# Causal attention steps: filler spread over the steps, convolution and memory work placed later

## The chip, the cores and the metric

The kernel runs on one core of one Trainium2 chip. The core's engines each work through their own list of instructions: PE (TensorE, matrix products, whose operands are loaded by PEld), DVE (VectorE), ACT (ScalarE), POOL (GpSimd) and SP (SyncE, which here only issues loads). They wait for each other through semaphores. The metric is the device time of one execution in microseconds (us), less is better. Three runs of the kernel before gave 1738.46, 1740.9 and 1743.47 us; their median is 1740.9.

## The reference

Two transformer layers on 512 tokens of width 1024, in float32. What this change touches lies in the first: a causal attention with eight heads in two groups, a short convolution beside it, and a projection of a memory of 256 tokens.

```python
def first_block(x, mem, ...):
    u = rmsnorm(h, norm_mix_pre)
    proj = u @ w_in
    bg, cg, xin, q, kc, vc, ksl, vsl, kw, vw, gl = jnp.split(proj, cuts, axis=-1)
    y_conv = short_conv_mixer(bg, cg, xin, conv_w)     # bg * conv3(cg * xin)
    y_att = nsa_mixer(q, kc, vc, ksl, vsl, kw, vw, sigmoid(gl), ...)
    mixed = jnp.concatenate([rmsnorm(y_conv, norm_conv_out), rmsnorm(y_att, norm_attn_out)], axis=-1)
    h = h + rmsnorm(mixed @ w_out, norm_mix_post)
    mn = rmsnorm(mem, norm_mem)
    kx, vx = jnp.split(mn @ w_kv_x, 2, axis=-1)
    ...
```

With 512 keys, eight blocks of 64 and up to 16 selected, the selected branch and the window branch are both plain causal attention: two branches with the same masks.

## The kernel before

Every large product is computed in three passes of a reduced format: a weight chunk of up to 1 MB is loaded into `raw` (three slots), ACT casts it to `w_high` (`high`, line 945), POOL subtracts to get `w_low` (`low_parts`, line 801, four instructions of 512 columns a chunk), and PE adds high times high, high times low and low times high. A chunk's two 128-column tiles are cut into eight **pieces** each, one piece being three matmuls over one slice of 128 rows (`product` with `piece`, lines 2246 to 2248). Four chunks make the projections cg and xin (64 pieces over 512 tokens, the list `middle`), four more make kx, the memory's keys (64 pieces over 256 tokens, the list `late`).

The attention runs in **34 steps** (`for s in range(STEPS)` on each of PE, ACT, DVE and POOL). An item is one block of 128 queries, one branch and one head of each group; the query blocks come in the order 0, 3, 1, 2, so that steps 0 to 7 have 128 keys, 8 to 15 have 512, 16 to 23 have 256 and 24 to 31 have 384. In step s, in this order:

- PE multiplies queries by keys for item s into the banks `SB` (line 2484), then the step's pieces (`item_pieces(s)`), then turns the probabilities of item s-1 into the banks `TB`, one per group (`transpose_blocks`, line 2222), then multiplies the turned probabilities of item s-2 by the values (line 2511).
- DVE adds the mask and finds the extremum for both groups of item s (line 1752, the custom instruction that the order below calls ISA), then what else the step holds, then copies the second group's turned probabilities of item s-1 out of its bank to `probT` (line 1766). Every fourth step it also scales a finished branch (`branch_out`, line 1741).
- ACT takes the exponential of item s for both groups (line 1090), copies the first group's turned probabilities (line 1100), casts and copies for the pieces, and does what else the step holds.

PE's turning of a group waits for the copy of the item before out of the same bank; its scores wait for DVE's reductions of the step before.

Beside the attention the steps hold, before the change: the pieces of cg and xin, eight a step in steps 0 to 7, none in 8 to 12, and kx, three a step from step 13; one tile of the convolution on DVE in each of steps 5 to 8 (`conv`, lines 1676 to 1683), its square on ACT a step later; the memory's two halves turned on PE at the end of steps 9 and 10 (`turn`), with their gains and low parts on DVE (`ql`, lines 1534 and 1541) and their casts on ACT (`hi`, line 968) one step later; the sum of the convolution's squares on PE at the end of step 10 (128 matmuls of one column, line 2522), its root on ACT (two table loads), its spreading over the partitions by one matmul in step 11 (line 2527), and the scaled tiles on DVE in steps 12 and 13 (`conv_scaled`, line 1699), which go through the two slots of `qbuf`, cast by ACT and subtracted by POOL.

What stands in a step is set by a few constants (line 523):

```python
STAT_STEP, CONV_STEP, MEM_STEP, SUM_STEP, KX_STEP = 3, 5, 9, 10, 13
KX_N = [3] * 20 + [4]
```

## Time and profile before

| | us |
|---|---|
| median of three runs | 1740.9 |
| profiled execution, own time | 1742.11 |
| profiled execution, span | 1740.4 |
| PE busy | 1666.9 (96%) |
| PEld busy | 1325.8 (76%) |
| DVE busy | 632.5 (36%) |
| ACT busy | 666.8 (38%) |
| POOL busy | 733.4 (42%) |

The span runs from the first to the last instruction on the chip. The page cuts it into 40 slices of 43.5 us; of these two lines each digit is a share in tenths, 9 being 90% or more, and PEclk is the TensorE clock that was granted:

```profile
PE   7989899979999999999998999999999999999999
PEclk9999899999999999999999999999999999999999
```

A busy PE is not PE at its peak, since matmuls overlap and their ends are modelled; idle time of an engine that is not the bottleneck costs nothing. The steps run from 146 to 304 us.

### The profile page before, as it was taken

Reading aid. Unit: us, or ns where it says so; the run is one execution under the profiler, and the core shown is the slowest. Engines: PE = TensorE matmul, PEld = TensorE weight load, DVE = VectorE, ACT = ScalarE, POOL = GpSimd, SP = SyncE. Lnnn points to the kernel's source line nnn. Section 1 sums busy time; section 2 is a strip of 40 time slices with the busy share of each in tenths; the row PEclk is TensorE's granted clock in tenths of the full one; section 3 lists DMA queues with packets and bytes.
Section 4 is the critical chain, followed back from the end, with each engine's and each line's share of the span. In section 5 each row is a group of like instructions: output and inputs, shape, how many; then the busy total and the mean of one; then the engine's idle time right before and its main releaser. Section 6 shows DMA issues by size and latency. Waiting matters only on the chain. (4 is left out here: it accounts for less than half of the span.)

```text
span 1740.4 us, 22686 instructions
## 1 busy us (share of the span) xinstructions
PE 1666.9 (96%) x8699; PEld 1325.8 (76%) x8699; DVE 632.5 (36%) x1169; ACT 666.8 (38%) x1005; POOL 733.4 (42%) x639
## 2 busy tenths in 40 slices
PE   7989899979999999999998999999999999999999
PEld 5767668757668888878877787767778888888887
DVE  6432765272324111101137534454556331213131
ACT  4223567363344233231235534443554431313140
POOL 5223334463143443454443544323454354444443
PEclk9999899999999999999999999999999999999999
DMA  5243202232131433343231234222254323232321
GB/s 175 75 145 83 72 26 74 85 132 70 41 96 43 127 97 97 97 143 92 71 108 49 93 101 140 77 83 84 74 200 151 97 73 97 97 97 97 97 98 49
DMA packets 152876, 165.55 MB, mean 95 GB/s; under 512 B 11981, under 2 KB 114496, under 8 KB 152768
## 3 DMA queue, kind: packets, MB, share of 16 engines
q1 hardware_dynamic: 145152, 150.69, 27.1%
q10 hardware_dynamic: 7616, 13.41, 2.2%
q8 instruction: 69, 1.13, 0.3%
q14 instruction: 39, 0.32, 0.1%
HBM read 155.17 MB, written 9.30 MB: 94 GB/s over the span
## 5 line engine op out<-in xcount | busy, mean ns | idle before, releaser
L801 POOL TENSOR_TENSOR w_low<-raw,w_high 128x512 fp32r<-128x512 f32 x505 | 671.5, 1362 | 888.2 <-ACT w_high L945 887.8
L945 ACT CAST w_high<-raw 128x2048 fp32r<-128x2048 f32 (+1 forms) x128 | 241.2, 1884 | 255.6 <-PE bank L2329 242.3
L2334 PE MATMUL bank<-xT_high,w_high 128*128 128x512 f32 (+1 forms) x672 | 249.2, 376 | 0.0
L2335 PE MATMUL bank<-xT_low,w_high 128*128 128x512 f32 (+1 forms) x672 | 248.8, 375 | 0.0
L2325 PE MATMUL bank<-w_high,hid_high 128*128 128x512 f32 x432 | 172.0, 398 | 0.3 <-ACT w_high L945 0.3
L2326 PE MATMUL bank<-w_high,hid_low 128*128 128x512 f32 x432 | 171.8, 398 | 0.0
L2338 PE MATMUL bank<-xT_high,w_low 128*128 128x512 f32 (+1 forms) x672 | 156.6, 375 | 0.7 <-POOL w_low L801 0.7
L2246 PE MATMUL bank<-xT_high,w_high 128*128 128x512 f32 (+1 forms) x360 | 152.4, 423 | 3.7 <-DVE xT_low L1541 3.2
L2335 PEld LDWEIGHTS bank<-xT_low,w_high 128*128 128x128 f32 x672 | 127.3, 189 | 22.4
L2334 PEld LDWEIGHTS bank<-xT_high,w_high 128*128 128x128 f32 x672 | 127.2, 189 | 22.4
L2248 PE MATMUL bank<-xT_high,w_low 128*128 128x512 f32 (+1 forms) x360 | 142.6, 396 | 0.0
L2247 PE MATMUL bank<-xT_low,w_high 128*128 128x512 f32 (+1 forms) x360 | 142.0, 394 | 0.0
L2338 PEld LDWEIGHTS bank<-xT_high,w_low 128*128 128x128 f32 x672 | 121.0, 189 | 23.6 <-POOL w_low L801 1.3
L2329 PE MATMUL bank<-w_low,hid_high 128*128 128x512 f32 x432 | 120.4, 399 | 1.7 <-POOL w_low L801 1.7
L2325 PE MATMUL bank<-w_high,xT_high 128*128 128x512 f32 x256 | 102.3, 400 | 3.5 <-DVE xT_low L1541 3.5
L2326 PE MATMUL bank<-w_high,xT_low 128*128 128x512 f32 x256 | 100.8, 394 | 0.0
L2329 PEld LDWEIGHTS bank<-w_low,hid_high 128*128 128x128 f32 x432 | 82.0, 190 | 22.3 <-POOL w_low L801 2.4
L2325 PEld LDWEIGHTS bank<-w_high,hid_high 128*128 128x128 f32 x432 | 81.6, 189 | 20.4 <-ACT w_high L945 0.7
L2326 PEld LDWEIGHTS bank<-w_high,hid_low 128*128 128x128 f32 x432 | 81.7, 189 | 19.8
L2198 DVE TENSOR_TENSOR h<-h,bank 128x512 f32<-128x512 f32 x40 | 27.5, 688 | 172.9 <-PE bank L2329 172.8
L2246 PEld LDWEIGHTS bank<-xT_high,w_high 128*128 128x128 f32 (+1 forms) x360 | 67.9, 189 | 27.8 <-issue 9.0
L1902 DVE TENSOR_TENSOR qbuf<-silu,bank 128x512 f32<-128x512 f32 x22 | 15.1, 688 | 187.8 <-PE bank L2338 187.8
(427 smaller groups left out, 2542.9 us busy)
## 6 DMA issues: line engine op xcount, KB each, us to landing
raw<-in_w_in SPq DMA_DIRECT2D x33, 1024.0 KB, 5.0
raw<-in_w_down SPq DMA_DIRECT2D x26, 1024.0 KB, 5.0
raw<-in_w_gate_up SPq DMA_DIRECT2D x44, 512.0 KB, 5.0
raw<-in_w_up SPq DMA_DIRECT2D x16, 1024.0 KB, 5.2
raw<-in_w_kv_x SPq DMA_DIRECT2D x8, 1024.0 KB, 5.2
raw<-in_w_out SPq DMA_DIRECT2D x8, 1024.0 KB, 5.0
gate_dram<-qbuf ACTq DMA_DIRECT2D x20, 256.0 KB, 2.0
sg<-gate_dram ACTq DMA_DIRECT2D x6, 768.0 KB, 5.3
```

The costliest lines, as they stand in the source:

```text
L801: ins = pool.tensor_tensor(low[:, cs], full[:, cs], high[:, cs], ALU.subtract)
L945: own.tell(act.copy(split_slot(c, wh), split_slot(c, raw)), wh_done)
L2198: own.tell(dve.tensor_tensor(y, y, src[:, :], ALU.add), dense_v)
L2246: pe.matmul(ps, ah, bh, start=first, stop=False)
L2247: pe.matmul(ps, ah, bl, start=False, stop=False)
L2248: return pe.matmul(ps, al, bh, start=False, stop=last)
L2325: pe.matmul(ps[:, :], xh[:, k, js], ch[:, q, :], start=first and q == 0, stop=False)
L2326: pe.matmul(ps[:, :], xl[:, k, js], ch[:, q, :], start=False, stop=False)
L2329: mm = pe.matmul(ps[:, :], xh[:, k, js], cl[:, q, :], start=False, stop=last and q == len(ks) - 1)
L2334: pe.matmul(ps[:, t0:t1], ch[:, k, cs], xh[:, k, t0:t1], start=q == 0, stop=False)
L2335: pe.matmul(ps[:, t0:t1], ch[:, k, cs], xl[:, k, t0:t1], start=False, stop=False)
L2338: mm = pe.matmul(ps[:, t0:t1], cl[:, k, cs], xh[:, k, t0:t1], start=False, stop=q == len(ks) - 1)
```

## The change

The pieces of cg and xin are spread over steps 0 to 12, five each and four in the last; the pieces of kx begin in step 18, four each. Steps 13 to 17 hold no pieces. The four convolution tiles stand in steps 8, 10, 12 and 13, the memory's turns in steps 14 and 16, the sum of squares in step 19, where it now comes ahead of the step's pieces, the spreading in step 20, the scaling in steps 21 and 22. The scaled tiles are written over `yconv` itself and not into `qbuf`, so that DVE no longer waits for POOL there. `kxT`, which lay over `yconv`, is now written while `yconv` is still read, so `kxT` and `vx` swap their places. Two of the squares of attention rows move from steps 20 and 21 to 23 and 24.

```diff
--- before.py
+++ after.py
@@ -333,7 +333,7 @@
                   at("blocks_v", 20448, [P, CMP // 2, GROUPS * NCMP]))
         prob = at("prob", 16448, [P, 2, 2, S])
         probT = at("probT", 24640, [P, 2, 2, ST, P])
-        kxT, vx = at("kxT", 69696, [P, KT, MEM]), at("vx", 61504, [P, MT, D])
+        kxT, vx = at("kxT", 61504, [P, KT, MEM]), at("vx", 69696, [P, MT, D])
         qT = at("qT", 32832, [P, PER_GROUP, S])
         kT = at("kT", 41024, [P, 2, S])
         kvn = at("kvn", 45120, [P, ST, S])
@@ -520,8 +520,12 @@
         def pieces(*names):
             return [(c, k, q) for name in names for c in G[name].chunks for k in range(2) for q in range(8)]
         early, middle, late = pieces("bg"), pieces("cg", "xin"), pieces("kx")
-        STAT_STEP, CONV_STEP, MEM_STEP, SUM_STEP, KX_STEP = 3, 5, 9, 10, 13
-        KX_N = [3] * 20 + [4]
+        STAT_STEP, KX_STEP, SUM_STEP = 3, 18, 19
+        MID_N = [5] * 12 + [4]
+        CONV_STEPS, MEM_STEPS = (8, 10, 12, 13), (14, 16)
+        KX_N = [4] * 16
+        assert sum(MID_N) == len(middle) and len(MID_N) <= KX_STEP
+        assert all(sum(MID_N[:CONV_STEPS[ct]]) >= 32 + 8 * ct + 8 for ct in range(4))
         assert sum(KX_N) == len(late) and KX_STEP + len(KX_N) == 2 * ST * PER_GROUP + 2
 
         def cmp_pieces(c):
@@ -531,7 +535,8 @@
         def item_pieces(s):
 
             if s < KX_STEP:
-                return middle[8 * s:8 * s + 8]
+                o = sum(MID_N[:s])
+                return middle[o:o + sum(MID_N[s:s + 1])]
             o = sum(KX_N[:s - KX_STEP])
             return late[o:o + KX_N[s - KX_STEP]]
 
@@ -821,7 +826,7 @@
                 if SUM_STEP + 2 <= s < SUM_STEP + 4:
                     for ct in range(2 * (s - SUM_STEP - 2), 2 * (s - SUM_STEP - 2) + 2):
                         pool.wait_ge(conv_hi, ct + 1)
-                        own.tell(pool.tensor_tensor(xTl[:, ct, :], qbuf[:, ct % 2, :], xTh[:, ct, :].bitcast(F32),
+                        own.tell(pool.tensor_tensor(xTl[:, ct, :], yconv[:, ct, :], xTh[:, ct, :].bitcast(F32),
                                                     ALU.subtract), conv_lo)
                 ph = branch_step(s)
                 if ph is not None:
@@ -1064,7 +1069,7 @@
                 group_used(act, "xin")
                 for ct in (first, first + 1):
                     act.wait_ge(conv_q, ct + 1)
-                    own.tell(act.copy(xTh[:, ct, :], qbuf[:, ct % 2, :]), conv_hi)
+                    own.tell(act.copy(xTh[:, ct, :], yconv[:, ct, :]), conv_hi)
 
 
             for c in range(ST):
@@ -1100,8 +1105,8 @@
                     own.tell(act.copy(probT[:, i % 2, 0, 0:k, :],
                                       TB[0][:, 0:k * P].rearrange("p (k q) -> p k q", k=k)), pt_a)
                 pieces_out(item_pieces(s))
-                if CONV_STEP + 1 <= s < CONV_STEP + 5:
-                    conv_square(s - CONV_STEP - 1)
+                if s - 1 in CONV_STEPS:
+                    conv_square(CONV_STEPS.index(s - 1))
                 if s == STAT_STEP:
                     act.wait_ge(mem_in, 16)
                     stat(("mem", 0), mem_nat[:, 0, :], D)
@@ -1110,10 +1115,10 @@
                     conv_root()
                 if SUM_STEP + 2 <= s < SUM_STEP + 4:
                     conv_high(2 * (s - SUM_STEP - 2))
-                if MEM_STEP + 1 <= s < MEM_STEP + 3:
-                    hi(ntile["mem", s - MEM_STEP - 1])
-                if s in (20, 21, 29):
-                    att_square((20, 21, 29).index(s))
+                if s - 1 in MEM_STEPS:
+                    hi(ntile["mem", MEM_STEPS.index(s - 1)])
+                if s in (23, 24, 29):
+                    att_square((23, 24, 29).index(s))
                 if s == len(ITEMS):
                     k = STATS.index(("att", ATT_ORDER[0]))
                     own.tell(act.activation(rms[:, k:k + 3], rms[:, k:k + 3], ACT.Sqrt, bias=eps_col[:, 0:1],
@@ -1693,10 +1698,8 @@
 
                 dve.wait_ge(conv_bc, 1)
                 for ct in (first, first + 1):
-                    if ct >= 2:
-                        dve.wait_ge(conv_lo, ct - 1)
                     g = gcol[:, COL["norm_conv_out"] + ct:COL["norm_conv_out"] + ct + 1]
-                    own.tell(dve.scalar_tensor_tensor(out=qbuf[:, ct % 2, :], in0=yconv[:, ct, :], scalar=g,
+                    own.tell(dve.scalar_tensor_tensor(out=yconv[:, ct, :], in0=yconv[:, ct, :], scalar=g,
                                                       in1=bank[3][:, :], op0=ALU.mult, op1=ALU.mult), conv_q)
 
 
@@ -1753,8 +1756,8 @@
                             out=prob[:, s % 2, g, 0:n], in0=SB[g][:, 0:n], in1=causal[:, 512 - n:512],
                             scale=-HD ** -0.5, scalar=3e38, op0=ALU.add, op1=ALU.min, accum_out=small[:, o:o + 1]),
                             s_taken)
-                if CONV_STEP <= s < CONV_STEP + 4:
-                    conv(s - CONV_STEP)
+                if s in CONV_STEPS:
+                    conv(CONV_STEPS.index(s))
                 if SUM_STEP + 2 <= s < SUM_STEP + 4:
                     conv_scaled(2 * (s - SUM_STEP - 2))
                 if 1 <= s <= len(ITEMS):
@@ -1772,8 +1775,8 @@
                     xn("mem", 1, D)
                 if s == SUM_STEP + 1:
                     conv_inverse()
-                if MEM_STEP + 1 <= s < MEM_STEP + 3:
-                    ql("mem", s - MEM_STEP - 1)
+                if s - 1 in MEM_STEPS:
+                    ql("mem", MEM_STEPS.index(s - 1))
             first, second, third, last = ATT_ORDER
             xn("att", first, 512)
             own.link(branch_out(2 * ST - 1))
@@ -2483,6 +2486,16 @@
                         ps = slice(HD * g, HD * g + HD)
                         pe.matmul(SB[g][:, 0:n], qT[ps, t, qt * P:(qt + 1) * P], kT[ps, br, 0:n],
                                   start=True, stop=True).then_inc(s_done, 1)
+                if s == SUM_STEP:
+                    pe.wait_ge(conv_sq, 4)
+                    pe.wait_ge(o_taken, 4)
+                    for j in range(ST):
+                        for ct in range(4):
+                            for qs in QUARTERS:
+                                o = (ct % 2) * S + j * P + qs.start
+                                mm = pe.matmul(bank[3][qs, j:j + 1], stage[:, ct // 2, o:o + 32], ones[:, 0:1],
+                                               start=ct == 0, stop=ct == 3)
+                    mm.then_inc(conv_ss, 1)
                 if s == KX_STEP:
                     low_all("mem")
                 x_pieces(item_pieces(s))
@@ -2502,7 +2515,7 @@
                     ph = i // PER_GROUP
                     if i % PER_GROUP == 0 and ph >= 2:
                         pe.wait_ge(o_taken, ph - 1)
-                        if s == SUM_STEP + 4:
+                        if s == SUM_STEP + 3:
                             pe.wait_ge(conv_q, 4)
                     for g in range(GROUPS):
                         o = (PER_GROUP * g + t) * HD
@@ -2512,21 +2525,11 @@
                                                kvn[:, k, 256 * br + P + HD * g:256 * br + P + HD * g + HD],
                                                start=k == 0, stop=k == qt)
                     mm.then_inc(pv_done, 1)
-                if s == SUM_STEP:
-                    pe.wait_ge(conv_sq, 4)
-                    pe.wait_ge(o_taken, 2)
-                    for j in range(ST):
-                        for ct in range(4):
-                            for qs in QUARTERS:
-                                o = (ct % 2) * S + j * P + qs.start
-                                mm = pe.matmul(bank[3][qs, j:j + 1], stage[:, ct // 2, o:o + 32], ones[:, 0:1],
-                                               start=ct == 0, stop=ct == 3)
-                    mm.then_inc(conv_ss, 1)
                 if s == SUM_STEP + 1:
                     pe.wait_ge(conv_inv, 1)
                     pe.matmul(bank[3][:, :], ones[:, :], cdiag[:, :, :], start=True, stop=True).then_inc(conv_bc, 1)
-                if MEM_STEP <= s < MEM_STEP + 2:
-                    turn("mem", s - MEM_STEP)
+                if s in MEM_STEPS:
+                    turn("mem", MEM_STEPS.index(s))
 
             pe.wait_ge(conv_lo, 4)
             for i, c in enumerate(G["out"].chunks):
```

On DVE in step 13, before: the reductions of both groups, two scaled convolution tiles, then the copy of item 12's turned probabilities out of bank 5.

```order
L1752 ISA prob_57,small<-bank6,share 128x512
L1752 ISA small 128x1
L1752 ISA prob_57,small<-bank7,share 128x512
L1752 ISA small 128x1
L1699 SCALAR_TENSOR_TENSOR qbuf<-y_conv_68,gcol,bank3 128x512 x2
L1766 COPY probT_58<-bank5 128x512
```

The same step after; `zT`, `bgT` and `y_conv` are the convolution's operands and result:

```order
L1755 ISA prob_57,small<-bank6,share 128x512
L1755 ISA small 128x1
L1755 ISA prob_57,small<-bank7,share 128x512
L1755 ISA small 128x1
L1681 TENSOR_TENSOR zT_51<-zT_51,bank1 128x512
L1683 TENSOR_SCALAR qbuf<-zT_51,gcol 128x512
L1685 SCALAR_TENSOR_TENSOR qbuf<-zT_51,gcol,qbuf 128x512 x2
L1688 TENSOR_TENSOR y_conv_68<-qbuf,bgT_52 128x512
L1769 COPY probT_58<-bank5 128x512
```

Between the reductions and the copy, five instructions of the convolution's fourth tile stand in place of two products.

On PE, before, from the memory's first turn (end of step 9) to the scores of step 11; `mem_nat` is the memory, `stage` holds the convolution's squares, `prob` and `probT` the probabilities, `kvn` the values:

```order
L2222 MATMUL bank0<-ident,mem_nat_71 128x128 x4
L2222 MATMUL bank1<-ident,mem_nat_71 128x128 x4
L2484 MATMUL bank6<-kT_62,qT_61 128x512
L2484 MATMUL bank7<-kT_62,qT_61 128x512
L2222 MATMUL bank4<-ident,prob_57 128x128 x4
L2222 MATMUL bank5<-ident,prob_57 128x128 x4
L2511 MATMUL bank2<-kvn_63,probT_58 64x64 x16
L2522 MATMUL bank3<-ones,stage 32x1 x64
L2222 MATMUL bank0<-ident,mem_nat_71 128x128 x4
L2222 MATMUL bank1<-ident,mem_nat_71 128x128 x4
L2484 MATMUL bank6<-kT_62,qT_61 128x512
L2484 MATMUL bank7<-kT_62,qT_61 128x512
```

After, from the memory's second turn (end of step 16) to the first piece of kx (step 18), whose operands `memT_high` and `memT_low` are that turned memory:

```order
L2225 MATMUL bank0<-ident,mem_nat_71 128x128 x4
L2225 MATMUL bank1<-ident,mem_nat_71 128x128 x4
L2487 MATMUL bank6<-kT_62,qT_61 128x256
L2487 MATMUL bank7<-kT_62,qT_61 128x256
L2225 MATMUL bank4<-ident,prob_57 128x128 x2
L2225 MATMUL bank5<-ident,prob_57 128x128 x2
L2524 MATMUL bank3<-kvn_63,probT_58 64x64 x16
L2487 MATMUL bank6<-kT_62,qT_61 128x256
L2487 MATMUL bank7<-kT_62,qT_61 128x256
L2249 MATMUL bank0<-memT_high_53,w_high 128x256
L2250 MATMUL bank0<-memT_low_54,w_high 128x256
L2251 MATMUL bank0<-memT_high_53,w_low 128x256
```

One step, not two, now lies between the second turn and the first product that reads it, and no piece stands in that step. The sum of squares after, in step 19, with what precedes it on PE from the turning in step 18:

```order
L2225 MATMUL bank4<-ident,prob_57 128x128 x2
L2225 MATMUL bank5<-ident,prob_57 128x128 x2
L2524 MATMUL bank2<-kvn_63,probT_58 64x64 x8
L2487 MATMUL bank6<-kT_62,qT_61 128x256
L2487 MATMUL bank7<-kT_62,qT_61 128x256
L2496 MATMUL bank3<-ones,stage 32x1 x64
```

The 64 products (two instructions each on the chip) moved from between two blocks of values and memory to behind the scores of 256 keys.

## Rows read from the trace of the kernel before

**Rows 1.** Windows, steps 8 to 12 and 13 to 33; columns in the row above:

```profile
core 0: us, PE busy (x) PEld busy (x) DVE busy (x) ACT busy (x) POOL busy (x), PEclk, DMA share, GB/s
198.88:232.69 33.81, 25.64 (x316) 15.96 (x312) 23.65 (x46) 16.79 (x34) 3.85 (x3) 0.75 0.11 32
232.69:304.33 71.64, 71.55 (x860) 57.19 (x860) 42.19 (x119) 53.67 (x126) 31.55 (x25) 1.00 0.18 60
```

**Rows 2.** Timeline of PE, step 2: start, duration, engine, line, operation:

```profile
159.13 0.50 PE L2246 MATMUL bank<-xT_high,w_high 128*128 128x512 f32 x1
...
164.71 0.38 PE L2222 MATMUL bank<-ident,prob 128*128 128x128 f32 x2
```

**Rows 3.** Timeline of PE, steps 8 to 10, rows with idle before them:

```profile
202.55 0.45 PE L2222 MATMUL bank<-ident,prob 128*128 128x128 f32 x1 [2.28 <-DVE probT L1766]
...
216.88 1.17 PE L2522 MATMUL bank<-ones,stage 128*32 128x1 f32 x120 [1.57 <-DVE share L1741]
...
220.40 0.29 PE L2522 MATMUL bank<-ones,stage 128*32 128x1 f32 x8 [2.36 <-issue]
```

**Rows 4.** Timeline of PE, step 14, 512 keys:

```profile
236.98 1.13 PE L2484 MATMUL bank<-kT,qT 64*128 64x512 f32 x4
...
238.03 0.38 PE L2246 MATMUL bank<-memT_high,w_high 128*128 128x256 f32 x1
...
239.22 1.04 PE L2222 MATMUL bank<-ident,prob 128*128 128x128 f32 x8
240.18 1.15 PE L2511 MATMUL bank<-kvn,probT 128*64 128x64 f32 x32
241.26 1.13 PE L2484 MATMUL bank<-kT,qT 64*128 64x512 f32 x4
```

**Rows 5.** Timeline of PE, steps 18 and 19, 256 keys:

```profile
254.92 0.60 PE L2222 MATMUL bank<-ident,prob 128*128 128x128 f32 x4
255.45 0.69 PE L2511 MATMUL bank<-kvn,probT 128*64 128x64 f32 x16
256.06 0.70 PE L2484 MATMUL bank<-kT,qT 64*128 64x256 f32 x4
256.69 0.38 PE L2246 MATMUL bank<-memT_high,w_high 128*128 128x256 f32 x1
```

**Rows 6.** Windows, five stretches around idles of PE (columns as in rows 1):

```profile
202.50:212.80 10.30, 9.12 (x41) 5.21 (x41) 7.08 (x15) 5.37 (x12) 0.00 (x0) 0.50 0.22 75
219.60:226.40 6.80, 6.00 (x28) 3.85 (x27) 2.78 (x6) 3.78 (x7) 0.00 (x0) 0.50 0.01 2
316.80:319.80 3.00, 0.64 (x6) 0.39 (x4) 1.83 (x3) 1.47 (x2) 0.00 (x0) 1.00 0.00 0
923.50:926.10 2.60, 0.21 (x1) 0.00 (x0) 2.47 (x4) 1.73 (x4) 0.00 (x0) 1.00 0.01 3
926.10:929.60 3.50, 3.08 (x14) 3.09 (x15) 2.50 (x4) 2.97 (x6) 0.94 (x1) 0.51 0.02 5
```

**Rows 7.** Timeline, a convolution tile in step 8; last, products and POOL's split in step 7:

```profile
203.90 0.69 DVE L1676 TENSOR_TENSOR zT<-zT,bank 128x512 f32<-128x512 f32 x1
...
205.15 1.54 DVE L1680 SCALAR_TENSOR_TENSOR qbuf<-zT,gcol,qbuf 128x512 f32<-128x512 f32 x2
...
207.44 0.29 DVE L1766 COPY probT<-bank 128x128 f32<-128x128 f32 x1
...
197.06 3.35 DVE L1680 SCALAR_TENSOR_TENSOR qbuf<-zT,gcol,qbuf 128x512 f32<-128x512 f32 x2
...
194.19 5.67 POOL L801 TENSOR_TENSOR w_low<-raw,w_high 128x512 fp32r<-128x512 f32 x4 [6.43 <-ACT w_high L945]
```

**Rows 8.** Timeline of DVE, 512 keys: first of two reductions, copy:

```profile
239.32 0.69 DVE L1752 CUSTOM_DVE_ANT_0 prob<-bank,share 128x512 f32<-128x512 f32 x1
...
240.79 0.69 DVE L1766 COPY probT<-bank 128x512 f32<-128x512 f32 x1
```

**Rows 9.** Timeline of DVE, second half of the memory:

```profile
228.25 1.42 DVE L1534 TENSOR_TENSOR qbuf<-bank,gcol 128x512 f32<-128x512 f32 x2
...
229.75 1.42 DVE L1541 TENSOR_TENSOR memT_low<-qbuf,memT_high 128x512 fp32r<-128x512 f32 x2
```

## The prediction

> **What bounds the kernel now.** I read the page first: PE is busy for 96% of the span, so only a stretch in which PE stands idle or runs at the lower of its two clocks can give time back. The slices of the page show one such stretch around 200 to 230 us, inside the 34 attention steps. The view by windows then cuts it out: from the scores of step 8 to those of step 13 it lasts 33.81 us, PE is busy for 25.64 of them, and the mean granted clock is 0.75 [rows 1]. The steps behind it, 13 to 33, with three kx pieces each, have PE busy for 71.55 of 71.64 us at full clock: there nothing but PE's own work counts. The timeline names what PE waited for in steps 8 to 12: a copy of the probabilities on DVE (2.28 us), a product on DVE (1.57), and 2.36 that follow no wait at all, in the middle of 128 tiny matmuls [rows 3].
>
> What this stretch loses: 33.81 - 25.64 = 8.2 us idle. Within it the clock fell twice to 1.2 GHz, for 10.3 and 6.8 us, with PE busy for 9.1 and 6.0 of them [rows 6]; the same work at 2.4 GHz takes half, so 7.6 us more are lost. In all: 15.7 us. A change that only moves the same PE work can win no more than that, 0.9% of the time.
>
> **The change, part by part.** No instruction is added or removed on PE, the order shows them moved; so the new time is the old one, less 15.7, plus what the new order loses.
>
> Filler in steps 0 to 12: five pieces instead of eight and then none. Eight pieces took 164.71 - 159.13 = 5.58 us [rows 2], so five take about 3.5. A step of 512 keys is scores 1.05, turning 0.96, values 1.08 [rows 4], 3.09 us together, with filler 6.6. DVE needs in such a step 1.47 for its two reductions and 0.69 for its copy [rows 8], and 3.54 for a convolution tile [rows 7]: 5.7, under 6.6. So the convolutions in steps 8, 10 and 12 are covered, and the idle and the fall of the clock that steps 8 to 10 had go. Beside POOL's split of a chunk DVE's products are slow: two took 3.35 us in step 7 and 1.54 in step 8 without it [rows 7]. The split of the first kx chunk now falls into step 10, where a tile at twice the time (7.1) would end DVE's copy at 1.05 + 1.47 + 7.1 + 0.69 = 10.3 after the step's begin; PE wants it at 1.05 + 3.5 + 0.96 + 1.08 + 1.05 + 3.5 + 0.48 = 11.6. Covered, so I cost these steps at nothing (0 to 1).
>
> Step 13 has the fourth convolution tile and no filler. Count from its scores. DVE: scores end 1.05, reductions 2.52, convolution 6.06, copy of item 12 at 6.75. PE: scores 1.05, turning 2.01, values 3.09, scores of step 14 at 4.14, first half of the turning 4.62; the second half overwrites what DVE is still copying and waits until 6.75. **2.1 us**. Bounds: nothing, if the convolution's start is early, and 2.5 if ACT's copy comes late too. Queued behind this wait are the values, the turning of the memory and the scores of step 15, on which DVE and ACT both depend, so nothing makes it up.
>
> Steps 14 to 17 have no filler either, and now the two turns of the memory. Per half, ACT gets two casts and DVE 2.9 us of products and differences [rows 9]. DVE then has 1.47 + 0.69 + 2.9 = 5.1 in a step of 3.1, but a light step behind it, and ACT's exponentials queue behind its casts. PE loses nothing if the two-step chain absorbs it and at most the 2.0 by which DVE is over at each turn; I take 0.75 at each, **1.5** (0 to 4).
>
> Step 18: PE waits for the whole memory before its first kx piece, and the second half was turned only in step 16. From the scores of step 17 (256 keys: scores 0.63, turning 0.53, values of the last 512-key item 1.08 [rows 4, 5]) PE is ready at 0.63 + 0.53 + 1.08 + 0.63 = 2.87. DVE can begin its copy at 1.16, 0.69 at most, then 2.9 for the memory: 4.8. **1.9 us** (1 to 2.5). Before, the same wait lay two steps behind the turn and cost nothing [rows 1].
>
> Step 19: the 128 tiny matmuls now wait for DVE's fourth branch product; PE has values and scores (0.61 + 0.63) beside DVE's copy and product (about 0.5 and 0.7, a little more for two small ones): **0.5** (0 to the 1.6 of before). The idle of 2.36 behind 120 of them is not explained by a semaphore, and I keep it: **2.4** (0 to 2.8).
> By the Trainium skill, "Runtime: NRT & Kernel Launch", section "Instruction fetch mechanics", instructions arrive in blocks and the cost of crossing a block is "mostly hidden"; the row's 2.36 us disagree if they are such a crossing. By that rule the sum would be 2.4 less, since a burst that lies otherwise in its block pays nothing.
>
> Steps 20 and 22: the spread of the scale waits for reciprocal and product on DVE behind a copy, about 0.9, and the values of step 22 for four scaled tiles instead of two steps' grace, about 0.8: **1.7** (0.7 to 2.5). The filler of 1.6 us covers the rest.
>
> Scaling in place: DVE loses its wait on POOL; PE was never waiting for it [rows 1], so nothing. kx pieces, four a step instead of three: the same PE work, in steps that are PE's own. POOL's and SP's queues: the split of the first chunk behind the steps is asked for in step 30 instead of 29, three steps ahead of its use; no DMA issue changes its place among SP's. Nothing.
>
> Sum of waits: 2.1 + 1.5 + 1.9 + 0.5 + 2.4 + 1.7 = 10.1. Their bounds add up to 1.7 and 16.9. None of them holds the time in which one engine's end reaches the next engine, and a late step makes the next one late, so I go above their sum, to 11.6 us.
>
> **The clock** is the last term. An idle of about 2 us let it fall in two cases (2.28 at 202.55 [rows 3], where the first slow stretch begins; PE busy 0.21 of 2.6 us before 926 [rows 6]) and did not in a third (busy 0.64 of 3.0, clock 1.00 throughout [rows 6]). The shortest fall shown lasted 3.5 us with PE busy 3.1 of them at half speed [rows 6], a loss of 1.75. The new order has three places of the kind: step 14, step 18, and the burst of step 19. The burst's idles of 1.57 and 2.36 stand before and at the head of the second slow stretch [rows 3, 6]. I take the burst surely and the others at two in three: 2.33 x 1.75 = 4.1 us.
>
> New loss 11.6 + 4.1 = 15.7, old loss 15.7: **no change**. The profiled execution took 1742.1 (span 1740.4), 1.2 above the median of the runs shown, so the same sum gives 1740.9; I say 1741. The change moves the hole from steps 8 to 12 to steps 13 to 20 and halves its waits on DVE, but lays it where the steps are PE's, so that each slow stretch counts in full.
>
> **Rivals.**
> *Faster.* The waits of steps 13 to 18 don't appear, for the convolution in step 13 runs ahead of need and the memory is ready in time; PE stays busy and the clock falls only at the burst. Left: 0.5 + 2.4 + 1.7 + 1.75 = 6.3, so 9.4 less: 1731.5. For it: steps of 512 keys without filler ran at PE's pace as soon as DVE had no convolution. Against: step 13 has one.
> *The burst's idle depends on where the burst stands in PE's stream of instructions*, and goes with the move: 2.4 less, 1738.5. For it: the row names no one who was waited for. Against: the same 120 matmuls run at the same rate in any place. The Trainium skill, "Runtime: NRT & Kernel Launch", speaks for it. The time stays within no change.
> *Slower.* After each of the three waits the steps without filler can't keep PE busy, and the slow clock lasts as it does now, 17.1 us in two falls [rows 6], 8.5 each. In PE's own steps that costs 4.2 a fall: 11.6 + 12.7 = 24.3 against 15.7, 8.6 more: 1749.5. It decides from the point where a second fall lasts over 5 us. For it: falls of that length stand in this very stretch. Against: from step 18 PE has filler, and in [rows 6] a busy PE got its clock back at once.
> That the change doesn't do what it says is excluded for the order of work; but the filler is even only over 0 to 12 and 18 to 33, and steps 13 to 17 get none.
>
> **How the numbers follow.** My forecast 0.55, the burst's idle gone 0.17, faster 0.14, slower 0.14. About 0.3%, 5.2 us, is what a measurement of this kernel can tell from no change. The first two cases lie within it: 0.72; faster 0.14, slower 0.14. The range leaves out the outer part of both outer cases and holds the bounds of the waits in the middle: 1735.5 to 1747.5.
>
> **What would show it.** Right: a PE idle of about 2 us before the second half of a turning in step 14, ended by DVE's copy; one of about 2 before the first kx piece, ended by the memory's low part; an idle without a releaser in or just behind the 128 matmuls; no idle in steps 8 to 12; clock 0.5 once to three times between 215 and 255 us. Wrong: PE busy and the clock full from step 8 to 18 (then it is faster), or a clock of 0.5 for over 15 us (slower), or an idle in steps 8 to 12 with the filler there.

## The result and the profile after

The changed kernel took 1737.74 us in the median of 20 runs (1735.39 to 1740.31), the kernel before 1740.51 beside it: a ratio of 0.9986, 95% interval 0.998 to 0.9992. That is 2.5 us or 0.14% less by the ratio, faster than what scatter explains, though within the 0.3% that the prediction had called no change. The forecast was 1741. All ratios here are of executions in the chip's usual state; one of e15's eleven, at 3184 us, was not in it and is left out.

The page of the changed kernel: busy time by engine, then the slices.

```profile
PE 1665.4 (96%) x8699; PEld 1326.1 (76%) x8699; DVE 627.9 (36%) x1169; ACT 666.6 (38%) x1005; POOL 731.5 (42%) x639
...
PE   7989989979989999999998999999999999999999
...
PEclk9999989999999999999999999999999999999999
```

PE did the same 8699 matmuls. The fifth slice of PE's row, 174 to 217 us, rose from 8 to 9 and the sixth, to 261 us, fell from 9 to 8: the hole lies later. Of PEclk, too, the fifth rose from 8 to 9 and the sixth fell from 9 to 8. This execution took 1740.31 us, the longest of the 20. The 34 steps, from the first scores to the first product behind them, by windows (columns as in [rows 1]), the kernel before and then the changed one:

```profile
146.29:304.33 158.04, 149.79 (x1458) 114.80 (x1458) 89.01 (x222) 96.36 (x214) 56.22 (x43) 0.95 0.21 64
```

```profile
147.97:304.27 156.30, 147.73 (x1458) 114.83 (x1458) 85.24 (x222) 96.32 (x214) 55.16 (x43) 0.97 0.20 60
```

The steps became 1.74 us shorter. To read the two rows one more number is needed, PE's busy time in them at full clock: it is 143.22, from a kernel below whose clock in the steps was 1.00. So the kernel before lost 158.04 - 149.79 = 8.25 us idle and 149.79 - 143.22 = 6.57 to the slow clock; the changed one 8.57 idle and 4.51 to the clock. **The idle time did not fall at all. What fell is the slow clock.** Of the idle before, 2.36 were the burst's [rows 3], so the other waits grew by 2.7 us.

The waits of the changed kernel, timeline of PE (the last bracket is the idle before the row and what ended it):

```profile
175.15 0.42 PE L2225 MATMUL bank<-ident,prob 128*128 128x128 f32 x2 [0.78 <-ACT probT L1105]
...
220.26 0.63 PE L2225 MATMUL bank<-ident,prob 128*128 128x128 f32 x4 [0.27 <-ACT probT L1105]
222.89 0.63 PE L2225 MATMUL bank<-ident,prob 128*128 128x128 f32 x4 [2.00 <-DVE probT L1769]
223.44 1.97 PE L2524 MATMUL bank<-kvn,probT 128*64 128x64 f32 x32
225.35 1.82 PE L2225 MATMUL bank<-ident,mem_nat 128*128 128x128 f32 x8
...
231.66 1.06 PE L2225 MATMUL bank<-ident,prob 128*128 128x128 f32 x8 [0.69 <-ACT probT L1105]
...
236.24 0.63 PE L2225 MATMUL bank<-ident,prob 128*128 128x128 f32 x4 [0.78 <-ACT probT L1105]
...
240.39 0.48 PE L2249 MATMUL bank<-memT_high,w_high 128*128 128x256 f32 x1 [1.81 <-DVE memT_low L1546]
...
245.90 1.24 PE L2496 MATMUL bank<-ones,stage 128*32 128x1 f32 x128 [0.58 <-DVE share L1744]
...
249.41 0.58 PE L2251 MATMUL bank<-memT_high,w_low 128*128 128x256 f32 x1
...
255.68 1.13 PE L2530 MATMUL bank<-conv_scale,ones 128*128 128x512 f32 x2 [0.90 <-DVE conv_scale L1694]
...
263.58 0.63 PE L2524 MATMUL bank<-kvn,probT 128*64 128x64 f32 x14 [0.76 <-DVE y_conv L1702]
```

Against [rows 3]: the idles of steps 8 to 10 are gone, new ones of 2.00 and 1.81 stand in steps 14 and 18, and the burst runs in one piece, x128 in 1.24 us, where before it stopped for 2.36 behind x120. After the idle of 2.00 the values take 1.97 us instead of 1.15 [rows 4], which is the slow clock. The three slow stretches of this execution, by windows:

```profile
223.45:226.85 3.40, 3.40 (x40) 3.28 (x40) 2.48 (x8) 2.85 (x6) 0.61 (x1) 0.50 0.00 0
240.55:243.95 3.40, 3.40 (x16) 3.12 (x16) 0.68 (x4) 1.43 (x5) 0.00 (x0) 0.50 0.00 0
247.35:250.75 3.40, 3.40 (x16) 2.95 (x15) 0.00 (x0) 0.45 (x3) 3.40 (x4) 0.50 0.00 0
```

One stands behind the wait of step 14, one behind that of step 18, one behind the burst; before, two stretches lasted 10.3 and 6.8 us [rows 6]. The timed executions bear this out. Beside each other on one chip (e11 below), 11 executions of the changed kernel had a mean granted clock of 0.988 in the median and 34 of the kernel before 0.986; those with the same clock took about the same time, at 0.988 for instance 1738.5 and 1738.1 us in the mean.

### The profile page after: what moved, and what is told of

Read it like the earlier page. It is cut to its first block and busy times, and to the rows that moved or that the text cites. A ratio compares the mean times of both kernels' runs of the same rounds, so it can differ in the third digit from the quotient of the medians.

```text
span 1738.6 us, 22685 instructions
## 1 busy us (share of the span) xinstructions
PE 1665.4 (96%) x8699; PEld 1326.1 (76%) x8699; DVE 627.9 (36%) x1169; ACT 666.6 (38%) x1005; POOL 731.5 (42%) x639
## 3 DMA queue, kind: packets, MB, share of 16 engines
q8 instruction: 69, 1.13, 0.3%
## 5 line engine op out<-in xcount | busy, mean ns | idle before, releaser
L2249 PEld LDWEIGHTS bank<-xT_high,w_high 128*128 128x128 f32 (+1 forms) x360 | 68.4, 190 | 31.7 <-issue 12.8
```

The costliest lines, as they stand in the source:

```text
L2249: pe.matmul(ps, ah, bh, start=first, stop=False)
```

## The experiments

Ratios are to the kernel before, timed beside each. Two questions were asked: why the burst's idle went, and whether the new waits count.

### Where the burst lies in PE's stream (e1, e2, e5)

The page has this row for both kernels, the queue that loads PE's instructions (packets, MB, share):

```profile
q8 instruction: 69, 1.13, 0.3%
```

1.13 MB in 69 packets is 16.4 KB each, and PE's 2 x 8699 matmuls and loads and 335 other instructions in 69 packets are 257 each: an estimate from these of 256 instructions a block. Counted in PE's list, the burst begins at instruction 2001 before and at 2732 after. A window counts a packet whole where the packet begins, so it shows as 82 GB/s in a window of 0.2 us with no other transfer; the window's DMA share times 16 engines times 0.2 us is how long it took. The kernel before and the changed one:

```profile
217.60:217.80 0.20, 0.20 (x44) 0.20 (x37) 0.20 (x1) 0.19 (x2) 0.20 (x1) 1.00 0.37 82
```

```profile
247.00:247.20 0.20, 0.20 (x17) 0.18 (x8) 0.00 (x0) 0.20 (x1) 0.20 (x1) 1.00 0.29 82
```

The first began 0.8 us behind the burst's start and took 1.2 (0.37 x 16 x 0.2), so it ended 1.5 ahead of the end of the idle [rows 3]. The second began 1.1 behind the start and took 0.9, so it ended 1.4 ahead of the product at 249.41, which follows its predecessor 0.06 us later than the others do. So both kernels have a late fetch; in the second, pieces at half clock covered it. Three kernels only shift the stream, by products put into PE's first long idle:

```diff
             pe.transpose(SB[1][:, 0:8], rows_in[0:8, :], ident[0:8, 0:8]).then_inc(vec_tr, 1)
+            for _ in range(N):
+                pe.matmul(bank[3][0:32, 0:1], ident[:, 0:32], ident[:, 0:1], start=True, stop=True)
```

**e1**, the changed kernel, N = 9. Expected: 

> The changed kernel with nine small matrix products of one column (18 in the trace, 36 instructions with their loads) put into PE's first long idle, 5 us in which it waits for the first rows. Nothing else changes but the place of all later instructions in PE's stream. Theory A (the idle of 2.36 us that the burst of 128 tiny matmuls had before the change is a late fetch of instructions, and whether it shows depends only on where the burst stands in the stream; its absence is most of the gain): 36 instructions further on the burst stands about as it stood before the change, so an idle of about 2.3 us without a releaser comes back behind about 120 of the 128, and the time is 2.4 us above the changed kernel's, a ratio to the kernel before of about 1.000. Theory B (the idle went because of what now stands around the burst, filler behind it and a shorter wait ahead of it; the gain is from the waits and the clock): no such idle, ratio 0.9986 as for the change.

Measured: 0.9984 (0.9972 to 0.9995), and no idle. The timeline of PE and the window with the packet:

```profile
245.78 1.24 PE L2498 MATMUL bank<-ones,stage 128*32 128x1 f32 x128 [0.58 <-DVE share L1744]
```

```profile
242.20:242.40 0.20, 0.20 (x3) 0.20 (x2) 0.00 (x0) 0.00 (x0) 0.00 (x0) 0.50 0.42 82
```

The packet began 3.5 us ahead of the burst's start and took 1.3. So the place alone, as theory A had it, does not bring the idle; what differs is that the fetch came ahead of the burst.

**e2**, the kernel before, N = 32. Expected: 

> The kernel before with 32 small matrix products of one column (64 in the trace, 128 instructions with their loads) put into PE's first long idle; nothing else changes. Theory A (late fetch, decided by the burst's place in the stream): the idle of 2.36 us behind 120 of the 128 tiny matmuls is gone, the time is about 2.4 us less, a ratio of 0.9986, as much as the whole change gave. Theory B (the idle belongs to what stands around the burst): it stays at 2.36 and the ratio is 1.000.

Measured: the idle is gone, as A said, but the ratio is 0.9993 (0.9984 to 1.0002), not 0.9986, though the interval does not exclude that. PE's wait for the spread of the scale grew from 0.69 to 1.49 us: something takes the place of a part of the idle (e16 below).

**e5**, the changed kernel, N = 5, so that a block begins two instructions behind the burst's first, after its wait. Expected: 

> The changed kernel with five small products of one column (20 instructions with their loads) in PE's first long idle. The two kernels with a gap of 0.69 and 0.98 us behind the burst (the fourth tile behind the copy; the memory in steps 13 and 15) had it 278 instructions behind the burst's first one, and the kernel before had its 2.36 us 240 behind it; the two places lie 769 instructions apart in the stream, three times 256 and one. In each the gap ended 3.4 to 3.7 us after the burst's start. Theory A (the next 256 instructions are asked for when PE's sequencer comes to the block ahead, here only once the burst's wait is over, and they need 3.5 us): with 20 instructions more ahead the gap stands 258 behind the burst's first instruction, at the second matmul of the first piece, and has its full size, 3.5 less the 1.2 of the burst, 2.2 to 2.4 us; the time is about 2 us above the changed kernel's, a ratio of 0.9995 to 1.0. Theory B (the idle of before came from what stood around the burst): no gap, 0.9986.

Measured: timeline of PE, and the window with the packet.

```profile
243.18 1.23 PE L2498 MATMUL bank<-ones,stage 128*32 128x1 f32 x128 [0.41 <-DVE share L1744]
244.34 0.39 PE L2249 MATMUL bank<-memT_high,w_high 128*128 128x256 f32 x1
246.98 0.58 PE L2250 MATMUL bank<-memT_low,w_high 128*128 128x256 f32 x1 [2.25 <-issue]
```

```profile
244.10:244.30 0.20, 0.20 (x36) 0.20 (x26) 0.00 (x0) 0.17 (x3) 0.20 (x1) 1.00 0.43 82
```

The idle came back at the very instruction that the count gave, the second matmul of the first piece, and ended 3.80 us behind the burst's start, 1.5 behind the end of a packet that began 0.9 behind that start and took 1.4. Nothing around the burst had changed, so what stands around it (B) is not the cause. The time was 1.0017 (1.0009 to 1.0026): 0.0031 or 5.4 us above the changed kernel, more than the idle's 2.25. The rest goes with the clock: executions of e5 and of the changed kernel (with e11) that had the same mean clock lie 2.2 us apart at 0.989 (1739.8 and 1737.6) and 3.1 at 0.987 (1742.6 and 1739.4), but the median clock is 0.986 in e5 and 0.988 in the other. In this trace the slow stretch behind the burst lasted 6.8 us (245.1 to 251.9) instead of 3.4.

### What the idle is worth in the old order (e12 to e16)

**e12**, the kernel before with the scaling in place alone.

```diff
-        kxT, vx = at("kxT", 69696, [P, KT, MEM]), at("vx", 61504, [P, MT, D])
+        kxT, vx = at("kxT", 61504, [P, KT, MEM]), at("vx", 69696, [P, MT, D])
...
-                    if ct >= 2:
-                        dve.wait_ge(conv_lo, ct - 1)
-                    own.tell(dve.scalar_tensor_tensor(out=qbuf[:, ct % 2, :], in0=yconv[:, ct, :], scalar=g,
+                    own.tell(dve.scalar_tensor_tensor(out=yconv[:, ct, :], in0=yconv[:, ct, :], scalar=g,
```

Expected: 

> The kernel before with the scaling in place alone (and kxT and vx in each other's places, as in the change). Theory A (in the old order three kx pieces a step stand over DVE's scaling and PE never waits for it): nothing, ratio 1.000, the 2.36 us behind 120 of the tiny matmuls stay. Theory B (the wait on POOL hid something): 1 us less, 0.9994.

Measured: 1.0001 (0.9992 to 1.0009), as A said. But the idle, which should have stayed, was not there. The window with its packet, and PE's timeline:

```profile
215.60:215.80 0.20, 0.20 (x12) 0.20 (x8) 0.20 (x1) 0.17 (x2) 0.00 (x0) 1.00 0.42 82
```

```profile
217.52 1.24 PE L2520 MATMUL bank<-ones,stage 128*32 128x1 f32 x128 [1.58 <-DVE share L1739]
...
226.02 1.12 PE L2525 MATMUL bank<-conv_scale,ones 128*128 128x512 f32 x2 [3.07 <-DVE conv_scale L1689]
```

The packet began 1.8 us ahead of the burst and took 1.3, and PE waited 3.07 for the spread. PE's list of instructions is that of the kernel before.

That left open whether the kernel before has its idle always. **e13** and **e14**, the kernel before, unchanged. Expected: 

> The kernel before itself, one more profiled execution. Theory A (the gap is a property of the place, so every execution has it): 2.36 us behind 120 of the 128 tiny matmuls. Theory B (the place is on the edge, 15 instructions of the new block stand ahead of the burst's wait, and it depends on the execution whether the fetch is asked for before the wait or behind it): the fetch lands either about 2 us ahead of the burst and there is no gap, with the wait for DVE's spread of the scale 1.5 to 3.1 us instead of 0.69, or 0.7 us behind its start and the gap is there.

 And: 

> As the run before it, a third execution of the kernel before: gap by theory A, one or the other by theory B.

Measured: both have it, 2.36 and 2.13 us, with the packet beginning 0.8 and 0.9 us behind the burst's start. Timeline of PE of the first:

```profile
217.52 1.17 PE L2522 MATMUL bank<-ones,stage 128*32 128x1 f32 x120 [1.57 <-DVE share L1741]
221.04 0.29 PE L2522 MATMUL bank<-ones,stage 128*32 128x1 f32 x8 [2.36 <-issue]
...
228.91 1.13 PE L2527 MATMUL bank<-conv_scale,ones 128*128 128x512 f32 x2 [0.59 <-DVE conv_scale L1689]
```

Three executions of three, as A said, but e12 has the same list without the idle, so the place alone does not settle it. Why e12's packet began earlier is not explained.

**e15**, the kernel before with N = 60, a block begins one instruction behind the burst's first. Expected: 

> The kernel before with 60 small products of one column (240 instructions with their loads) in PE's first long idle, so that a block of 256 begins one instruction behind the burst's start, behind its wait. The gap of 2.2 to 2.4 us must come, behind the whole burst, 257 instructions from its start, ahead of the memory's turn. Theory A (the kernel before has the gap in every execution): same time as the kernel before, 1.000. Theory B (it has it in some only): slower than the kernel before, 1.0005 to 1.0015.

**e16**, N = 32 again, beside it. Expected: 

> The kernel before shifted by 128 instructions, in which the gap did not come (0.9993 at its first timing), beside the last on the same chip. Theory A: 0.9985 to 0.9993, 1.5 to 2.9 us under the one with the gap, and that is what the gap was worth in the old order. Theory B: 1.000 to 0.9993, nearer to the kernel before than the one with the gap is.

Measured: e15 1.0009 (1.0 to 1.0018), which fits both, with the idle where it was counted to fall, behind the whole burst:

```profile
215.85 1.23 PE L2524 MATMUL bank<-ones,stage 128*32 128x1 f32 x128 [1.58 <-DVE share L1741]
219.43 1.97 PE L2222 MATMUL bank<-ident,mem_nat 128*128 128x128 f32 x8 [2.35 <-issue]
...
227.03 1.13 PE L2529 MATMUL bank<-conv_scale,ones 128*128 128x512 f32 x2 [0.70 <-DVE conv_scale L1689]
...
231.45 1.13 PE L2486 MATMUL bank<-kT,qT 64*128 64x512 f32 x4
```

e16 1.0001 (0.9992 to 1.001), nearer to B, without it:

```profile
220.78 1.24 PE L2524 MATMUL bank<-ones,stage 128*32 128x1 f32 x128 [1.57 <-DVE share L1741]
...
229.28 1.13 PE L2529 MATMUL bank<-conv_scale,ones 128*128 128x512 f32 x2 [3.07 <-DVE conv_scale L1689]
230.34 1.75 PE L2486 MATMUL bank<-kT,qT 64*128 64x512 f32 x4
...
235.08 1.13 PE L2486 MATMUL bank<-kT,qT 64*128 64x512 f32 x4
```

The last row of each is the scores of step 13. From the burst's end to the spread pass 229.28 - 222.02 = 7.26 us (7.26 in e12, too): ACT's root and table load, its two casts of the memory, then on DVE the memory's low part, two reductions, a copy, the reciprocal and the product. PE's own work, the memory's turning, scores, turning and values, fills 4.2 of them at full clock, and 3.07 are waited. With the idle PE came out of the burst at half clock, DVE's reductions waited for its scores, and PE in turn waited only 0.70.

So in the old order the shorter wait hides a part of the idle, but not the whole: the spread begins 11.2 us behind the burst's start in e15 (11.4 in the kernel before) and 8.5 in e16, e12 and e2. In e16 and e12 half of the 2.7 is lost again, as the clock falls behind the wait of 3.07 (the next scores take 1.75 us and not 1.13). The scores of step 13 come 15.6 us behind the burst's start in e15, 15.8 in the kernel before, 14.3 in e16 and e12, and 12.9 in e2. By the traces the idle is thus worth 1.3 to 2.9 us there, 0.08 to 0.17%. The times can't tell this from nothing: one kernel gave 0.9993 (e2) and 1.0001 (e16). In the new order the spread waits 0.90 in each kernel, with the idle (e5) or without, since the product it waits for comes behind DVE's copy in that step; there the idle counts in full (from the burst's start to the spread, 12.8 us in e5 and 9.6 in e1).

### The waits of steps 13 to 18 (e3, e4, e6, e7)

**e3**, the fourth tile behind the copy.

```diff
-                if s in CONV_STEPS:
+                if s in CONV_STEPS[:3]:
                     conv(CONV_STEPS.index(s))
...
                     own.tell(dve.tensor_copy(probT[:, i % 2, 1, 0:k, :],
                                              TB[1][:, 0:k * P].rearrange("p (k q) -> p k q", k=k)), pt_v)
+                if s == CONV_STEPS[3]:
+                    conv(3)
```

Expected: 

> The changed kernel with DVE's fourth convolution tile behind, not ahead of, its copy of the turned probabilities in step 13. Theory A (every wait in the steps without filler counts in full, and an idle of 2 us pulls the clock down): the wait of 2.00 us in step 14 goes, PE's scores of step 15 then wait about 0.5 us for DVE's reductions, and the scores of step 15 stand 2.3 to 2.9 us earlier, the first of the three slow stretches is gone; about 2.3 us less than the changed kernel, a ratio of about 0.9973. Theory B (DVE has more work in steps 13 to 17 than PE, so the wait only moves): the idles of PE between step 13 and the first kx piece sum up to the same 5.6 us, ratio 0.9986.

Measured: 0.9965 (0.9952 to 0.9977), the lowest of all. Timeline of PE, and the window of all steps:

```profile
222.15 1.13 PE L2489 MATMUL bank<-kT,qT 64*128 64x512 f32 x4 [0.84 <-DVE small L1755]
223.88 1.06 PE L2227 MATMUL bank<-ident,prob 128*128 128x128 f32 x8 [0.60 <-ACT probT L1105]
...
243.38 0.39 PE L2253 MATMUL bank<-memT_high,w_low 128*128 128x256 f32 x1 [0.69 <-issue]
```

```profile
145.80:297.62 151.82, 143.22 (x1459) 110.69 (x1459) 85.28 (x223) 96.39 (x214) 55.25 (x43) 1.00 0.21 62
```

The 2.00 became 0.84 and 0.60, and PE's waits in steps 13 to 18 sum up to 4.88 us against 5.55: 0.67 less, where A had 1.5 less and B nothing. The idle of all steps stayed, 151.82 - 143.22 = 8.60 against 8.57, as the late fetch took 0.69. The time is A's, and in this trace it came from the clock, which did not fall once. The row at 243.38 is the late fetch again, 278 instructions behind the burst's first as in the changed kernel, now without a slow clock over it; e4, e6 and e8 have 0.98, 0.78 and 0.77 at that instruction.

The other three move the memory's turns: e4 to steps 13 and 15, e7 the same with the tile of e3, e6 to 14 and 15 with it.

```diff
-        CONV_STEPS, MEM_STEPS = (8, 10, 12, 13), (14, 16)
+        CONV_STEPS, MEM_STEPS = (8, 10, 12, 13), (13, 15)
```

**e4**, expected: 

> The changed kernel with the memory's two turns in steps 13 and 15 instead of 14 and 16. Theory A (waits count one by one): the first turn (1.1 us of PE) falls into the time in which PE waits for DVE in step 14, and the wait of 1.81 us for the memory's low part ahead of the first kx piece goes with the slow stretch behind it; 2 to 4 us less than the changed kernel, a ratio of 0.9963 to 0.9975. Theory B (DVE bounds the steps without filler): DVE's 2.9 us of memory work now come ahead of step 15's reductions, the waits move to steps 15 to 17 with the same sum of about 5.6 us, ratio 0.9986.

Measured: 0.9974 (0.9963 to 0.9984). The 1.81 went and the 2.00 became 1.28, and 1.41 and 0.67 before scores (DVE's reductions) and 1.03 and 0.34 before turnings (ACT's copies) came; the steps' idle is 8.73. B on the waits, A's time: one slow stretch is left of three.

**e6**, expected: 

> The changed kernel with the fourth convolution tile behind the copy in step 13 and the memory's turns in steps 14 and 15. Theory A (each wait counts): against the kernel with the tile behind the copy alone (0.9965) the wait of 1.81 us ahead of the first kx piece goes for the most part, and DVE's 2.9 us of memory work, now in step 16 instead of 17, costs up to 1 us there; 1 to 2 us less, a ratio of about 0.9957. Theory B (DVE has 2.2 us of its own work a step and PE 3.1, and 9.3 us of convolution and memory on top: whatever the order, PE waits about 4.9 us in these steps): 0.9965.

Measured: 0.9973 (0.9962 to 0.9984). The 1.81 became 1.02 in step 15 and 1.34 in step 18. No gain over e3: B.

**e7**, expected: 

> The changed kernel with the fourth tile behind the copy and the memory's turns in steps 13 and 15. The first turn writes the bank that the fourth tile's first product empties, and that product now comes a copy later, so PE waits up to 1 us at the end of step 13. Theory A: the 1.81 ahead of the first kx piece goes, 1 us comes in step 13; ratio about 0.996. Theory B (PE waits about 4.9 us in these steps in any order): 0.9965.

Measured: 0.9994 (0.9985 to 1.0003), worse than either theory. The waits are 0.46 for the bank, 0.47, 1.42 and 1.34 before scores, 0.60 and 1.03 before turnings: moved, as B said, and more of them. Its profiled steps took 153.22 us, under the changed kernel's, so its median is not explained by the trace.

### Scaling in place in the new order, and the rest (e8 to e11)

**e8**, the changed kernel with the scaled tiles through qbuf again (the lines of e12's second part turned round, and the operands of ACT's and POOL's line with them). Expected: 

> The changed kernel with the in-place scaling undone: the scaled tiles go through the two slots of qbuf again, and DVE's third and fourth wait for POOL's first and second difference. Theory A (scaling in place was worth nothing, as the prediction had it): the wait of 0.76 us of the values in step 22 stays below 1, ratio 0.9986. Theory B (with the tiles in steps 21 and 22 and PE's values behind them it matters): POOL's two differences of 1.4 us each come ahead of DVE's third tile, the wait grows to 1.5 to 2.5 us, ratio 0.999 to 0.9996.

Measured: 1.0003 (0.9995 to 1.0012), B. Timelines of DVE and of PE:

```profile
259.20 0.75 DVE L1704 SCALAR_TENSOR_TENSOR qbuf<-y_conv,gcol,bank 128x512 f32<-128x512 f32 x1 [0.56 <-POOL xT_low L829]
260.52 0.75 DVE L1704 SCALAR_TENSOR_TENSOR qbuf<-y_conv,gcol,bank 128x512 f32<-128x512 f32 x1 [0.57 <-POOL xT_low L829]
```

```profile
261.42 0.69 PE L2526 MATMUL bank<-kvn,probT 128*64 128x64 f32 x16 [1.82 <-DVE qbuf L1704]
```

Two waits of 0.56 and 0.57 for POOL on DVE make PE's 0.76 into 1.82, and a slow stretch begins at 263.2. In the old order the scaling in place is worth nothing: e12 and e16, both without the burst's idle, take the same 14.3 us from the burst to the scores of step 13. In the new order it is worth about as much as the whole change, 0.0017 against 0.0014.

**e9** and **e10**, e3 and e6 with N = 32. Expected: 

> The changed kernel with the fourth tile behind the copy in step 13, and 32 small products of one column (128 instructions with their loads) in PE's first long idle, so that no block of 256 instructions begins within 100 of the burst's start. Theory A (the gap is a fetch that comes late when a block begins at the burst): the 0.69 us without a releaser behind the burst go, the other waits stay; 0.7 us less than with the tile alone (0.9965), ratio about 0.996. Theory B (a gap of this kind follows the burst wherever it stands): it stays at 0.7, 0.9965.

 And: 

> The same with the memory's turns in steps 14 and 15. Theory A (each wait counts): the gap of 0.78 behind the burst goes, ratio 0.7 us under that without the shift (0.9973), about 0.997, and no better than the tile alone with the shift, since the waits of steps 13 to 18 summed up to 4.1 and 4.9 us in the two and DVE bounds both. Theory B: the gap stays.

Measured: the fetch's idle is gone in both, as A said; the ratios are 0.9983 (0.9973 to 0.9993) and 0.9979 (0.997 to 0.9987), not under those of e3 and e6. The profiled steps, 151.77 and 150.42 us, are no longer than theirs. So e3 beats both kernels in its own comparison, but how much of its 0.9965 would stay is not settled.

**e11**, the changed kernel again. Expected: 

> The changed kernel itself, beside the others on the same chip: 0.9986, the waits at 2.0, 1.8 and 0.6 us as before, no idle without a releaser over 0.1 us as long as PE is at half clock behind the burst, and 0.7 to 1.0 us at the twelfth product of the first pieces if the clock is full there.

Measured: 0.9987 (0.9978 to 0.9996). The waits are the same to 0.01 us, but the clock is not: it did not fall behind the 2.00 nor behind the 1.81, and once for 6.8 us behind the burst, from 243.0. The idle of 0.50 at half clock was not expected; the clock had fallen only 1.0 us behind the burst's end. Timeline of PE:

```profile
220.87 0.63 PE L2225 MATMUL bank<-ident,prob 128*128 128x128 f32 x4 [2.00 <-DVE probT L1769]
...
222.51 1.09 PE L2225 MATMUL bank<-ident,mem_nat 128*128 128x128 f32 x8
...
244.41 0.58 PE L2251 MATMUL bank<-memT_high,w_low 128*128 128x256 f32 x1 [0.50 <-issue]
```

## Why the prediction missed

- **Steps 0 to 12.** No idle in steps 8 to 12, as forecast: five pieces cover a convolution tile. Missed was step 5: five pieces no longer cover ACT's two statistics with their table loads of step 3, and its copy comes 0.78 late.
- **Steps 13 to 18.** 2.1 forecast for step 14, 2.00 measured; 1.9 for step 18, 1.81: the way of counting DVE's row of work against PE's holds, but for 0.27 of ACT's copy in step 14. The 1.5 for steps 14 to 17, against 0.69 + 0.78 = 1.47, is luck in part. It was a choice, 0.75 for DVE's work at each turn, and both waits were ended by ACT's copy, which stands behind exponentials that wait for DVE's reductions. Ahead of the 0.78 DVE's reductions did follow the memory's low part at once, but ahead of the 0.69 they had themselves waited 2.34 us for PE's scores (timeline of DVE):

```profile
228.44 0.69 DVE L1755 CUSTOM_DVE_ANT_0 prob<-bank,share 128x512 f32<-128x512 f32 x1 [2.34 <-PE bank L2487]
...
232.26 1.42 DVE L1546 TENSOR_TENSOR memT_low<-qbuf,memT_high 128x512 fp32r<-128x512 f32 x2 [0.22 <-ACT memT_high L973]
233.72 0.42 DVE L1755 CUSTOM_DVE_ANT_0 prob<-bank,share 128x256 f32<-128x256 f32 x1
```

- **Steps 19, 20 and 22.** 0.5 forecast for the burst's wait, 0.58; 1.7 for spread and scaled tiles, 0.90 + 0.76 = 1.66.
- **The step that failed: the burst's idle of 2.4, kept "since it is not explained by a semaphore".** It measured 0 (0.50 behind the burst in e11). The second rival had the mechanism: the idle goes with the burst's place in the stream (e2, e5, e15), though the place alone does not settle it (e1, e12). The prediction gave that rival 0.17 and 1738.5. That 1740.9 x 0.9986 is the same 1738.5 is luck in part: with the idle in it the changed kernel lost 5.4 us, not 2.4 (e5), and other terms, the raise and the old loss below, were off as well.
By the Trainium skill, "Runtime: NRT & Kernel Launch", section "Instruction fetch mechanics", instructions come in 16 KiB blocks of 256. The 16.4 KB packets agree, and so do the idles: 240 behind 2001, 278 behind 2732 and 258 behind 2752 are 2241, 3010 and 3010, three blocks and one instruction apart. That a crossing is "mostly hidden" fits the rest of the stream, where no trace has an idle of PE without a releaser over 0.15 us; behind the burst, 256 instructions in 1.24 us, it cost 0.5 to 2.4 us in ten of these traces.
- **The raise from 10.1 to 11.6** for signal times was not there but for half, the 0.78 of step 5, which has another cause. Without the burst's idle the forecast waits were 7.7; 7.79 came, 8.57 with step 5.
- **The clock**, 4.1 forecast in 2.33 falls: 4.51 in three in one execution, 145.99 - 143.22 = 2.77 in another (e11, PE busy 145.99 in its steps). The size fits, between two executions that differ by 1.7.
- **The sum.** Forecast +3.4 idle and -3.5 clock, nothing in all. Measured +0.3 and -2.1 (the old clock loss, 7.6 by halving PE's busy time in [rows 6], is 6.57 by the busy times of the steps). What was too high is the idle, by 2.4 for the burst and 1.5 for the raise, less 0.8. e5, the changed kernel with the idle in it, shows what the forecast described: its steps take 157.61 us against 158.04 in these traces, the forecast's no change; in its median it was 0.17% slower than before.
- **"Scaling in place: nothing"** was right of the old order alone (e12, e16). In the new one the 0.8 forecast for the scaled tiles stood on it (e8).

## What to carry to other kernels

An idle without a releaser inside a run of very short instructions may be a late instruction fetch: look for the packet on the engine's instruction queue, count where the run begins in the engine's stream before you carry such an idle into a new order, and expect to gain or lose it with any edit ahead of it. Where several engines fill a hole, sum what each has to do before moving waits about: in six orders the sum of PE's idle moved from 8.0 to 8.7 us (7.2 to 9.1 with e9 to e11), while the slow clock cost between 0 and 6.6, so that what a reordering won in these traces was mostly the clock. Forecast the waits from engine rows as they add up, and leave out a raise that no row shows.

## What the runs showed of the hardware

- Where the packet with PE's next instructions began 0.8 to 1.2 us behind the burst's start and PE then stood idle, PE went on 1.3 to 1.5 us after the packet's end, 3.3 to 3.8 us behind the burst's start, in ten executions of eight kernels. Where it began 1.8 or 3.5 us ahead of the burst (e12, e1) there was no idle.
- The same idle does not always bring the clock down: 2.00 us in step 14 was followed by 1.2 GHz in the first execution of the changed kernel and not in the second (e11), and the 1.81 ahead of the first kx piece was not followed by it in e11 and e3. What decides it is open.
